# Taking out the constant matmuls that fill TensorE's waits in a two-layer decoder trunk

**Profile.** The page is one execution under the profiler, slowest core; times in us unless marked ns, Lnnn a source line. Parts: engine busy times, 40 slices in busy tenths (PEclk is TensorE's granted clock), DMA queues, the critical chain, the costliest instruction groups (busy, mean ns, idle before and its releaser), DMA issues.

```text
span 1069.9 us, 14489 instructions
## 1 busy us (share of the span) xinstructions
PE 1040.5 (97%) x6092; PEld 725.1 (68%) x6092; DVE 521.8 (49%) x735; ACT 399.0 (37%) x532; POOL 7.9 (1%) x24
## 2 busy tenths in 40 slices
PE   8999999999999999999899999999999999999996
PEld 7988889999883434343398888999998634343432
DVE  6859857856751111111187697586566411111112
ACT  6675446555431111111175744465543211111112
POOL 0000000000000000000000000000000000000000
PEclk9999999999999999999999999999999999999999
DMA  9535543335789999999855355433468899999993
GB/s 347 186 135 182 178 167 143 140 137 205 295 315 398 428 428 427 428 427 428 366 198 197 118 199 194 143 117 138 156 252 291 344 428 429 428 427 427 428 428 165
DMA packets 28870, 301.40 MB, mean 282 GB/s; under 512 B 3200, under 2 KB 3840, under 8 KB 4992
## 3 DMA queue, kind: packets, MB, share of 16 engines
q1 hardware_dynamic: 28080, 296.73, 69.6%
q10 hardware_dynamic: 720, 3.67, 0.9%
HBM read 299.34 MB, written 1.05 MB: 281 GB/s over the span
## 4 chain that ended last, share of the span: by engine, by line
PE 86%; DMA 8%; DVE 3%; issue 1%; ACT 1%; SPq 0%; DVEq 0%; POOL 0%; POOLq 0%
PE pS L1241 26%; PE pair L1121 8%; PE pair L1123 8%; PE pair L1122 7%; PE pair L1158 7%; PE pair L1159 7%; PE pair L1160 7%; DMA vat<-experts 3%; DMA wide<-experts 3%; PE pS L1329 2%; PE pO L1180 2%; PE pS L1342 1%; PE pair L1168 1%; PE pO L1416 1%; PE pair L1169 1%
## 5 line engine op out<-in xcount | busy, mean ns | idle before, releaser
L678 DVE TENSOR_TENSOR low<-raws,high 128x2048 fp32r<-128x2048 f32 x86 | 196.4, 2289 | 108.9 <-ACT high L364 108.9
L364 ACT ACTIVATE high<-raws 128x2048 fp32r<-128x2048 f32 x86 | 164.5, 1917 | 36.7 <-PE pair L1160 15.7
L1121 PE MATMUL pair<-high,act_h 128*128 128x512 f32 x352 | 141.0, 401 | 0.5 <-DVE act_l L961 0.5
L1158 PE MATMUL pair<-act_h,high 128*128 128x256 f32 x480 | 138.2, 288 | 0.0
L1123 PE MATMUL pair<-high,act_l 128*128 128x512 f32 x352 | 137.4, 390 | 0.0
L1122 PE MATMUL pair<-low,act_h 128*128 128x512 f32 x352 | 137.2, 390 | 0.0
L1241 PE MATMUL pS<-wide,s 128*64 128x512 f32 x576 | 129.0, 596 | 7.6 <-DMA wide<-experts 6.2
L1159 PE MATMUL pair<-act_l,high 128*128 128x256 f32 x480 | 135.7, 283 | 0.0
L1160 PE MATMUL pair<-act_h,low 128*128 128x256 f32 x480 | 135.7, 283 | 0.0
L1241 PE MATMUL pS<-raws,s 128*64 128x512 f32 x576 | 128.7, 596 | 0.4 <-DVE s L701 0.4
L1241 PEld LDWEIGHTS pS<-wide,s 128*64 128x64 f32 x576 | 39.6, 137 | 84.7 <-issue 70.8
(11 more groups left out here) (224 smaller groups left out, 1425.3 us busy)
## 6 DMA issues: line engine op xcount, KB each, us to landing
raws<-stream SPq DMA_DIRECT2D x88, 1024.0 KB, 4.9
raws<-experts SPq DMA_DIRECT2D x36, 2048.0 KB, 18.2
wide<-experts SPq DMA_DIRECT2D x36, 2048.0 KB, 19.9
vat<-experts SPq DMA_DIRECT2D x12, 2048.0 KB, 20.8
s<-experts SPq DMA_DIRECT2D x12, 2048.0 KB, 18.3
vat<-blockdiag ACTq DMA_DIRECT2D x2, 1024.0 KB, 6.5
vat<-norm_rows ACTq DMA_DIRECT2D x3, 512.0 KB, 3.6
xs<-x_in SPq DMA_DIRECT2D x2, 512.0 KB, 4.5
```

Source lines behind the costliest of these rows:

```text
L364: nc.scalar.activation(high[:, s, :], raws[:, s, :], ACT.Copy).then_inc(high_ready, 1)
L678: nc.vector.tensor_tensor(low[:, s, :], raws[:, s, :], high[:, s, :].bitcast(f32), ALU.subtract).then_inc(low_ready, 1)
L1121: mm(outs[t], xh(k0 + k, t), high[:, slot, w], start=start and k == 0, stop=False)
L1158: mm(o, high[:, slot, w], xh[:, k, :], start=k == 0, stop=False)
```

**Old kernel.**

| | before |
|---|---|
| median of 3 runs, us | 1069.83 (1069.34 to 1070.69) |
| profiled execution, its own time, us | 1071.72 |
| its span, us | 1069.9 |
| mean granted TensorE clock | 0.997 |
| PE busy | 1040.5 us (97%) |
| DVE busy | 521.8 us (49%) |
| ACT busy | 399.0 us (37%) |
| DMA, mean | 282 GB/s |
| `keep_warm` matmuls, line 1229 | 82 |

**Reference program.**

```python
def hybrid_layer(x, ...):
    h = rmsnorm(x, norm1)
    proj = h @ w_in                       # 1024 x 8704
    q, k, v, u, g_lru, merge_logits = jnp.split(proj, cuts, axis=-1)
    ...                                   # rotary; 3 groups of dilated window attention, 8 heads each
    rec = rg_lru(u_conv, ...)             # conv, block-diagonal gates, scan
    lru_out = jax.nn.gelu(g_lru) * rec
    mixed = gates[:, :, 0] * (attn @ w_proj_attn) + gates[:, :, 1] * (lru_out @ w_proj_lru)
    x = x + mixed @ w_out
    h2 = rmsnorm(x, norm2)
    x = x + moe_ffn(h2, ...)
    return x

def moe_ffn(h, ...):
    g_idx = jnp.argmax(g_logits, axis=-1)                 # top 1 of 4 groups
    top_v, top_i = lax.top_k(e_sel, TOP_K_IN_GROUP)       # top 2 of 4 experts in it
    ...
    for e in range(N_EXPERTS):                            # 16 experts, 1024 -> 512 -> 1024
        act = jax.nn.silu(xt @ w_gate[e]) * (xt @ w_up[e])
        out = out + combine[:, e:e + 1] * (act @ w_down[e])
```

**Modification.** Every call of `keep_warm` is removed, and so is the function. Everything else stays in its order; the waits are the same.

```diff
-            def keep_warm(count, b=1, rows=y_h):
-
-                for _ in range(count):
-                    mm(bank[b], ones[:, :], rows[:, 0:512], start=True, stop=True)
-
...
                         gather(flow, 3)
-                keep_warm(6, 0, act_h)
                 scatter(flow, n, PAIRS - 1, 1)
...
                 rounds, added = (more * MORE, more + 1) if l else (0, 1)
-                keep_warm(4 if l else 18)
                 eng.wait_ge(const_in, 32)
...
                 transpose_tile(l, 1)
-                keep_warm(3, 0)
                 eng.wait_ge(x2T_ready, l * 4 + 4)
                 route(1, range(4, KD)).then_inc(logits_done, 1)
-                keep_warm(13)
                 eng.wait_ge(table_zero, 5)
                 eng.wait_ge(sel_ready, l + 1)
...
                 mm(pS[:, 0:NE], ones[:, :], sel[:, 1, :], start=False, stop=True).then_inc(total_done, 1)
-                keep_warm(3)
                 gather_first(main, l, l)
...
                 moe(main, l)
-                if l < LAYERS - 1:
-                    keep_warm(10)
```

**Effect.** New time over old: 1.004, so close to no change.

| | before | after |
|---|---|---|
| median of 6 runs, us | 1070.54 (1069.34 to 1071.90) | 1075.48 (1073.68 to 1077.32) |
| ratio | | 1.004 (1.0031 to 1.005) |
| span of the profiled execution, us | 1069.9 | 1074.0 |
| mean granted clock | 0.997 | 0.984 |

A forecast was written before the change was run, and what follows sets the result against it. It took the chain of waits, not TensorE, to bound the kernel where the change acts, with expert phases ending on weight transfers. 1069.8 + 2.0 (routers) + 1.5 (boundary) + 0.8 (start) = 1074.1 us; predicted 1074.0 us, 1070.5 to 1079.0.

The forecast's parts named there:

- That nothing is gained by the matmuls' removal: Whole kernel: taking 82 matmuls out shortens nothing on the chain of waits; first term of the sum, 0.
- That the clock falls in the gaps of 4 us: Routers and layer boundary: idle TensorE lowers the granted clock from 1.00 to 0.50 in the three 4 us gaps.
- That a gap costs about 3 us at half clock: Each gap: about 3 us at half clock, estimated from the fall at the start of the kernel.
- a router: Router of each layer: half of 3 us lost at ranking and first gathers, minus what waits hide; +1 us, twice.
- The boundary, 1.5 us: Layer boundary: 4 us idle before the transposes, the units behind them bound by TensorE; +1.5 us.
- The gap before a layer's last scatter, 0: Last gap, before the final scatter: too short to cost anything; 0.
- The start, 0.8 us: Start of the kernel: low clock up to a microsecond or two longer; +0.8 us.
- That a late expert phase is passed on: Expert phase, right after the router: it can't absorb a late start, which is passed on; no separate size.
- a ring full at the start of the phase: Right after the router: DMA engines only 0.83 busy, the ring being full, until the first weights are used.
- The sum: Whole kernel: 1069.8 + 2.0 + 1.5 + 0.8 = 1074.1 us, chance of slower 0.75.

**Why the prediction was right in its total, and wrong inside.**

**Main cause.** The constant matmuls kept TensorE from idling while VectorE chose experts and while the norm between the layers ran. Without them each of these gaps grows to 3.8 us, the granted clock falls to 0.50 (1.2 GHz), and the real matmuls behind the gap run at that clock: in the first router the gathers start 0.21 us apart and not 0.12 us. The first expert matmul came 2.1 us (2.80 - 0.66) and 2.3 us (5.03 - 2.76) later for the two routers' sake, the second layer's first unit 1.45 us (2.88 - 1.43) for the boundary's, the first unit of all 0.7 us for the start's. With the routers' constant matmuls alone taken out the kernel took 1073.15 us, with them alone kept 1071.74 us, against 1070.42 us before: +2.7 and +1.3 us, together 4.0 of the 4.9 us.

**That nothing is gained by the matmuls' removal: right.** They had ended before the value that the next real matmul waits for: thirteen in the first router at 314.6 us, ahead of the ranking at 315.28 us, and at the boundary fourteen (10 and 4, which the prediction counts as ten) at 538.3 us, ahead of the transposes at 538.55 us. The ranking, the first matmul behind the thirteen, waited 0.68 us and waits 3.80 us without them; it starts 0.66 us later, which is what had been lost before it.

**That the clock falls in the gaps of 4 us: right.** It fell at both routers and at the boundary. The Trainium skill, TensorE: Matmul & The Clock Gate, "What's actually happening", says that the array's slow state is the default and activity releases it; the trace agrees, 1.00 before the gap at 312 us and 0.50 within it.

**That a gap costs about 3 us at half clock: wrong.** This step took the one low stretch visible at the start of the kernel before, 11.4 to 14.9 us, as the length for all. It was 10.2 us in both routers (313.3 to 323.6 us in the first) and 6.8 us at the boundary (538.6 to 545.4 us). In the routers the clock returned 7.4 to 7.6 us behind the first ranking matmul, that is at the end of the gathers. So a router cost 2.1 to 2.3 us and not 1.0 us. Part of the low stretch lies in the gap itself and is free, and part of what remains is hidden, since VectorE's chain, which ended at 321.5 us in the kernel before, would have held the experts back anyway. The size is not fixed either: with the routers' constant matmuls alone taken out, the clock returned 5.0 us behind the ranking in one layer, which cost 0.99 us as forecast, and 7.5 us behind it in the other, which cost 2.35 us, with the same gap and the same matmuls. What sets the length is not shown.

**The boundary, 1.5 us: right.** 1.45 us, and 1.54 us with the boundary's constant matmuls alone taken out, a kernel that took 1072.31 us against 1070.42 us.

**The gap before a layer's last scatter, 0: right.** TensorE idles 1.60 us there without the six constant matmuls, the granted clock stays at 1.00 from 530 to 537 us, and the first scatter matmul starts 3.54 us behind the last expert matmuls' start in both kernels (533.49 - 529.95 and 534.93 - 531.39).

**The start, 0.8 us: right once.** It was 0.7 us in the kernel after, and 0.0 us in two other kernels that started without them: the one with only the start's 18 taken out, at 1070.19 us against 1070.42 us, and the one with only the routers' kept. By the pace of the matmuls, the difference lies in the moment at which the clock came back. The same section of the Trainium skill says that this moment shifts from run to run for one kernel; here one group of 16 matmuls took 3.34 us in one kernel and 2.75 us in another with the same instructions ahead of it.

**That a late expert phase is passed on: right in the main.** In the kernel after, the DMA engines stood at 0.26 of their time from 326 to 328 us, waiting for TensorE to free the first buffers. The issue of the first layer's last expert transfer, at 492.3 us before, came 2.81 us later, behind a first expert matmul 2.80 us late; with 6 and with 18 extra matmuls put ahead of the experts it came 1.54 and 4.51 us later, behind 1.53 and 4.50 us. With the 6, 3.1 us put in over both layers came out as 1.8 us. What an expert phase gave back in these profiles is mostly time in which TensorE had waited for weights. The profile of the kernel before has such waits of 1.54 us (first layer, last weights, at 527 us) and 0.84 us (second layer, one of the first weight buffers, at 857 us). None of the four profiled kernels whose experts began late has either. Across the second of these places the lateness of the kernel after fell from 5.05 to 4.13 us. There the reason of the prediction, a ring full at the start of the phase, did not hold: in the second layer of the kernel before the DMA engines did not pause (0.91 to 1.08 of their time from 848 to 856 us). These waits also come and go where nothing is late: a kernel whose experts began on time had neither, and ended its first layer 1.8 us earlier than the profiled execution before.

**The sum.** The stages lost 0.66 + 2.14 + 1.45 + 2.27 = 6.5 us, and 4.9 us reached the end by the medians, 3.6 us the final norm by the two profiles. The forecast of 4.2 us fits by luck, because two misses met: the routers were priced 2.4 us too low, and nothing was allowed for the 1.6 us that did not reach the end. The 1.6 us are of the size of the waits for weights that a late expert phase does not have: 0.8 us per phase by the medians here and 0.65 us with the 6 extra matmuls (1.3 us of 3.1 us). How often these waits occur in executions that were not profiled stays open; the profiled execution before, at 1071.72 us, is 1.2 us above its median.

**What to carry to other kernels.**

Matmuls that fill a wait cost nothing as long as they end before the awaited value, and they pay where the work behind the wait is bound by TensorE. To price taking them out, count what runs behind the gap until the clock is back, not the gap, and do not take the length of one low stretch for another: they lasted 3.4 us at the start of the kernel before, 6.8 us behind the boundary and 6.8 or 10.2 us behind the same router gap. Where a ring of weight buffers is full at the start of a streaming phase, a late first use stops the stream as well; the phase here hid about as much of the lateness as TensorE had waited for weights before.

**What the runs showed that was not expected.**

- The same router gap in the same kernel cost 0.99 us in one layer and 2.35 us in the other, by when the clock returned.
- At the very start the granted clock reads 1.00 while six transposes take 1.51 us, as long as at 0.50 behind the boundary. Up to the first change on record the pace of the matmuls, and not that column, tells the clock.

```profile
10.00:11.00 1.00, 1.00 (x6) 1.00 (x7) 0.00 (x0) 1.00 (x2) 0.00 (x0) 1.00 0.97 410
```

- The last weights of the first expert phase landed between 525.1 and 527.7 us in four profiled executions that had started the phase within 0.1 us of each other, though the DMA engines moved 426 to 431 GB/s throughout most of it. The issue of that last transfer differed by under 0.1 us, and the DMA engines fell idle together, at 0.73, 0.79, 0.79 and 0.71 of their time in the microsecond from 530. So the transfer, and not the stream as a whole, ended early or late. Differences of under 2 us behind an expert phase can't be read from one profile of this kernel.
- In the profile of the kernel with eighteen more matmuls in each expert phase, TensorE's issue stalled for 2.05 us at the boundary, in front of a matmul that waited for nothing that the profile shows. With only the start's constant matmuls taken out it stalled for 0.48 us among the same constant matmuls of the boundary. The cause is open.
